# The routing tail of a mixer: where the power, the second half of a projection, the routing and y's rows stand

**Trace summary.** One profiled execution on the slowest core, in us unless ns is written; L12 is line 12 of the kernel. 1 busy time (PEld: TensorE's weight loads), 2 busy tenths in 40 slices (PEclk: granted clock), 3 DMA queues, 4 the chain that ended last, 5 costly groups with the idle time before them and its releaser, 6 DMA issues. The chain is left out here.

```text
span 2744.3 us, 39163 instructions
## 1 busy us (share of the span) xinstructions
PE 2494.5 (91%) x12218; PEld 1996.1 (73%) x12219; DVE 1705.5 (62%) x2646; ACT 1368.1 (50%) x1846; POOL 270.3 (10%) x360
## 2 busy tenths in 40 slices
PE   6899999989863999999999999999999999995597
PEld 5566777767652777878877878798879988973365
DVE  6566543344335887766778767766766667663565
ACT  3344454453112666655656665655655556552222
POOL 1111011010122000000000000000000000001131
PEclk9999999989875999999999999999999999997698
DMA  3064414435325899876869696966876669674641
GB/s 119 8 197 145 148 54 139 146 97 190 112 49 188 321 357 352 298 271 218 320 251 362 231 340 219 345 217 223 308 262 219 224 224 320 210 247 160 200 159 63
DMA packets 336791, 584.05 MB, mean 213 GB/s; under 512 B 17576, under 2 KB 114344, under 8 KB 336656
## 3 DMA queue, kind: packets, MB, share of 16 engines
q1 hardware_dynamic: 310000, 497.88, 52.2%
q0 software_dynamic: 16192, 47.11, 5.3%
q10 hardware_dynamic: 10528, 38.15, 3.8%
HBM read 496.53 MB, written 86.56 MB: 212 GB/s over the span
## 5 line engine op out<-in xcount | busy, mean ns | idle before, releaser
L1553 DVE TENSOR_TENSOR e_lo<-e_raw,e_hi 128x2048 fp32r<-128x2048 f32 x346 | 790.7, 2287 | 183.7 <-ACT e_hi L1383 183.4
L1383 ACT ACTIVATE e_hi<-e_raw 128x2048 fp32r<-128x2048 f32 x346 | 659.5, 1912 | 184.5 <-PE e_prod L1321 90.9
L1281 PE MATMUL e_prod<-e_xT,e_hi 128*128 128x448 f32 x1456 | 486.5, 385 | 1.7 <-ACT e_y L1410 1.7
L1283 PE MATMUL e_prod<-e_xT,e_lo 128*128 128x224 f32 x1664 | 410.5, 267 | 0.0
L1259 PE MATMUL e_prod<-e_hi,e_xT 128*128 128x512 f32 x1216 | 399.3, 400 | 0.0
L1283 PEld LDWEIGHTS e_prod<-e_xT,e_lo 128*128 128x128 f32 x1664 | 326.2, 196 | 6.1 <-issue 2.1
L1281 PEld LDWEIGHTS e_prod<-e_xT,e_hi 128*128 128x128 f32 x1456 | 283.3, 195 | 22.1 <-ACT e_y L1410 5.0
L1259 PEld LDWEIGHTS e_prod<-e_hi,e_xT 128*128 128x128 f32 x1216 | 232.2, 191 | 55.5 <-issue 2.2
L1259 PE MATMUL e_prod<-e_lo,e_xT 128*128 128x512 f32 x608 | 243.1, 400 | 1.7 <-issue 1.7
L1321 PE MATMUL e_prod<-e_hi,e_act_hi 128*128 128x512 f32 x568 | 229.5, 404 | 0.0
L1321 PE MATMUL e_prod<-e_hi,e_act_lo 128*128 128x512 f32 x568 | 224.1, 395 | 0.0
(11 more groups left out here) (313 smaller groups left out, 3847.2 us busy)
## 6 DMA issues: line engine op xcount, KB each, us to landing
e_raw<-in_w_e_dram SPq DMA_DIRECT2D x384, 1024.0 KB, 9.9
scratch_y<-m_zeros SPq DMA_DIRECT2D x23, 2048.0 KB, 10.6
scratch_y<-e_y ACTq DMA_DIRECT2D x32, 512.0 KB, 8.3
m_w_raw<-in_w_in_dram SPq DMA_DIRECT2D x24, 512.0 KB, 4.4
scratch_y<-e_y ACTq DMA_DIRECT2D x13, 384.0 KB, 9.5
m_prob<-in_x_dram SPq DMA_DIRECT2D x8, 512.0 KB, 4.0
m_w_raw<-in_w_out_dram SPq DMA_DIRECT2D x8, 512.0 KB, 4.2
m_kT<-in_x_dram SPq DMA_DIRECT2D x8, 512.0 KB, 4.1
```

The source lines that it names most:

```text
L1281: nc.tensor.matmul(out[:, :, 0:BR], w_hi[:, k, cols], xT[:, kk, :, :], start=kk == 0, stop=False)
L1283: ins = nc.tensor.matmul(out[:, 1, 0:BR], w_lo[:, k, cols], xT[:, kk, 0, :], start=False, stop=False)
L1383: nc.scalar.activation(hi[c % (AHEAD + 1)][:, :, :], raw[c % RAW][:, :, :], ACT.Copy).then_inc(s("hi"), 1)
L1553: nc.vector.tensor_tensor(lo[slot][:, :, :], raw[c % RAW][:, :, :], hi[slot][:, :, :].bitcast(F32), ALU.subtract).then_inc(s("lo"), 1)
```

**Old kernel.**

- time, median of 3 runs: 2738.93 us (2737.03 to 2739.26)
- the profiled execution: 2746.03 us, its span 2744.3 us
- mixer's projections (first to last): 622.3 to 795.1 us
- second-half adds of tiles 3, 4, 5 begin: 693.36, 724.34, 748.34 us
- experts' numbers (table) written: 835.64 to 836.12 us
- first work of VectorE after the barrier: 853.00 us
- first expert matmul: 878.25 us
- from one projection matmul to the next: 0.23 us at the full clock, 0.43 us at the half clock
- turning, routing and counting on TensorE, a step: 748.14 to 751.51 us
- TensorE busy, granted clock, 622 to 644 us: 22.00 of 22.00 us, 1.00
- TensorE busy, granted clock, 730 to 750 us: 15.36 of 20.00 us, 0.80
- TensorE busy, granted clock, 810 to 830 us: 12.17 of 20.00 us, 0.50
- TensorE busy over the whole span: 91%

**Reference program.**

```python
h = h + hybrid_mixer(rms_norm(h, g_attn), ...)      # ends in: mixed @ w_out
xn = rms_norm(h, g_moe)
logits = xn @ w_router + b_router
top_vals, top_idx = lax.top_k(logits, 4)
gates = softmax(top_vals)
# tokens are sorted by expert; each expert works on its rows in blocks
y = lax.map(expert_block, ...)                      # swiglu experts
h = h + sum over the 4 choices of gate * y[row of the choice]
h = h + sigmoid(rms_norm(h, g_ple) @ w_ple_gate) * (p @ w_ple_proj)
return rms_norm(h, g_final)
```

**Change tried.** Four things are moved. The squares of h, their mean and the power of tile t are now done in step t's own turn, ahead of GpSimd's scatters and of VectorE's `put`, where they came at the start of the next turn and, on GpSimd, behind the scatters. The second half of a projection goes to a PSUM bank of its own (a bank of `score[1]`) from tile 3 on, when attention's scores are done. On TensorE `route` and `count` come ahead of `turn_h`. y's row numbers are computed by VectorE at the start of the expert phase, so `onehot`, `place`, `first`, `pass_start`, and with them `tokens` and `lists_i`, live in SBUF until the kernel's end; the wait for the scatters moves from GpSimd's end of the mixer to just before its first fetch in the expert phase. Besides, one comparison of 128x4x32 takes the place of four of 128x32 (`onehot`), `chosen_sum` is updated first in `put`, and the shares of the last two tiles are taken after the table's spread.

```diff
@@ -205,6 +204,12 @@
 
         def bank(i):
             return first_banks[i] if i < len(first_banks) else proj[:, :]
+
+        OWN_BANK = NG - OUT
+
+        def out_bank(t, n):
+
+            return score[1][:, 0:HALF] if n and t >= OWN_BANK else proj[:, :]
 
         def bank_read(eng, i):
 
@@ -494,8 +499,6 @@
             nc.scalar.activation(lam_e[:, :], lam_s[:, :], ACT.Exp).then_inc(s("lam_s"), 1)
             copy_v(5)
             for n in range(LAST_STEP):
-                if 0 <= n - OUT - 1 < NT:
-                    square_h(n - OUT - 1)
                 if n >= 1 and n - 1 < NG:
                     copy_probT(n - 1, 0)
                 if n < NG:
@@ -524,6 +527,9 @@
                     copy_mix(n - 3)
                 if 0 <= n - OUT - 1 < NT:
                     store_hn(n - OUT - 1)
+                if 0 <= n - OUT < NT:
+                    square_h(n - OUT)
+                if 0 <= n - OUT - 1 < NT:
                     copy_hT(n - OUT - 1)
                 if 0 <= n - OUT - 2 < NT:
                     gate(n - OUT - 2)
@@ -578,8 +584,8 @@
                     cos_part(i)
                 if n + 1 < NG and not is_diff(n + 1):
                     diagonal(n + 1)
-                if 0 <= n - OUT - 1 < NT:
-                    t = n - OUT - 1
+                if 0 <= n - OUT < NT:
+                    t = n - OUT
                     pool.wait_ge(s("h_mean"), t + 1)
                     nc.gpsimd.tensor_tensor(h_rstd[:, t % 2:t % 2 + 1], h_rstd[:, t % 2:t % 2 + 1], g["minus_half"][:, 0:1],
                                             ALU.pow).then_inc(s("h_rstd"), 1)
@@ -593,7 +599,6 @@
                         nc.gpsimd.indirect_dma_start(
                             out=dram["lists"], out_offset=bass.IndirectOffsetOnAxis(ap=lists_i[:, t, k:k + 1], axis=0),
                             in_=tokens[:, t:t + 1], in_offset=None).then_inc(s("scattered"), 16)
-            pool.wait_ge(s("scattered"), 16 * NT * TOPK)
 
         @block.tensor
         def _(pe):
@@ -685,10 +690,14 @@
                 pe.wait_ge(s("probT"), turn_no(last, maps(last) - 1) + 1)
                 if b + 2 > NG - 1:
                     pe.wait_ge(s("mix"), b)
+                    pe.wait_ge(s("hT"), b + 2 - OUT)
                 nc.tensor.transpose(turned[:, 0, :], o_row[b % 2][:, :], ident[:, :]).then_inc(s("o_turned"), 1)
 
             def project_out(t, n):
-                if n:
+                if n and t >= OWN_BANK:
+                    pe.wait_ge(s("max1"), NG)
+                    pe.wait_ge(s("h1"), 2 * t)
+                elif n:
                     pe.wait_ge(s("h1"), 2 * t + 1)
                 else:
                     pe.wait_ge(s("stage_lo"), t + 1)
@@ -703,7 +712,7 @@
                             pe.wait_ge(s("place_read"), t - 3)
                 for k in range(KD):
                     for j, (a, w) in enumerate(((w_hi, x_hi), (w_hi, x_lo), (w_lo, x_hi))):
-                        ins = nc.tensor.matmul(proj[:, :], a[t % 2][:, k, :], w[:, k, n * HALF:(n + 1) * HALF],
+                        ins = nc.tensor.matmul(out_bank(t, n), a[t % 2][:, k, :], w[:, k, n * HALF:(n + 1) * HALF],
                                                start=k == 0 and j == 0, stop=k == KD - 1 and j == 2)
                 ins.then_inc(s("out"), 1)
 
@@ -717,7 +726,7 @@
                 ins.then_inc(s("h_turned"), 1)
 
             def route(t):
-                pe.wait_ge(s("h1"), min(2 * t + 6, 2 * NT))
+                pe.wait_ge(s("h1"), min(2 * t + (6 if t + 2 < OWN_BANK else 5), 2 * NT - 1))
                 if t + 2 >= NT and t:
                     pe.wait_ge(s("logits"), t)
                     if t > 1:
@@ -789,8 +798,6 @@
                     turn_row(n - 3)
                 if 0 <= n - OUT < NT:
                     project_out(n - OUT, 1)
-                if 0 <= n - OUT - 1 < NT:
-                    turn_h(n - OUT - 1)
                 if n == OUT + 2:
                     pe.wait_ge(s("w_r"), 80)
                     pe.wait_ge(s("iota"), 3)
@@ -798,6 +805,8 @@
                     route(n - OUT - 2)
                 if 0 <= n - OUT - 3 < NT:
                     count(n - OUT - 3)
+                if 0 <= n - OUT - 1 < NT:
+                    turn_h(n - OUT - 1)
             pe.wait_ge(s("place_read"), NT)
             pe.wait_ge(s("spread"), 1)
             nc.tensor.matmul(proj[:, 0:3 * NPASS], ones[0:NPASS, :], spread[0:NPASS, :, :].rearrange("p a n -> p (a n)"),
@@ -943,7 +952,7 @@
                     elif t == 0:
                         dve.wait_ge(s("negc_d"), 24)
                 at = slice(n * HALF, (n + 1) * HALF)
-                nc.vector.tensor_tensor(h1[t % 2][:, at], proj[:, :], x_again[:, at], ALU.add).then_inc(s("h1"), 1)
+                nc.vector.tensor_tensor(h1[t % 2][:, at], out_bank(t, n), x_again[:, at], ALU.add).then_inc(s("h1"), 1)
 
             def mean_h(t):
                 dve.wait_ge(s("h_ssq"), t + 1)
@@ -965,10 +974,10 @@
             def put(t):
                 oh = onehot[:, t, :, :]
                 dve.wait_ge(s("place_read"), t + 1)
+                nc.vector.tensor_tensor(chosen_sum[:, :], chosen_sum[:, :], chosen[t % 2][:, :], ALU.add).then_inc(s("chosen_sum"), 1)
                 own.step(nc.vector.tensor_tensor(place_e[:, :, :], oh, n_tmp[:, :].unsqueeze(1).broadcast_to([P, TOPK, E_]), ALU.mult))
                 settle(dve, s)
                 own.step(nc.vector.tensor_reduce(place[:, t, :], place_e[:, :, :], AX.X, ALU.add))
-                nc.vector.tensor_tensor(chosen_sum[:, :], chosen_sum[:, :], chosen[t % 2][:, :], ALU.add).then_inc(s("chosen_sum"), 1)
                 own.step(nc.vector.scalar_tensor_tensor(row_no[:, :], top_f[t % 2][:, 0:TOPK], float(T), place[:, t, :], ALU.mult, ALU.add))
                 nc.vector.tensor_copy(lists_i[:, t, :], row_no[:, :]).then_inc(s("lists"), 1)
 
@@ -996,8 +1005,8 @@
                 own.step(nc.vector.max_index(top_i[:, :], top[t % 2][:, :], logits[:, :]))
                 nc.vector.tensor_scalar(neg_top[t % 2][:, :], top[t % 2][:, 0:1], -1.0, None, ALU.mult).then_inc(s("neg_top"), 1)
                 own.step(nc.vector.tensor_copy(top_f[t % 2][:, :], top_i[:, :]))
-                for k in range(TOPK):
-                    own.step(nc.vector.tensor_scalar(onehot[:, t, k, :], experts[:, :], top_f[t % 2][:, k:k + 1], None, ALU.is_equal))
+                own.step(nc.vector.tensor_tensor(onehot[:, t, :, :], experts[:, :].unsqueeze(1).broadcast_to([P, TOPK, E_]),
+                                                 top_f[t % 2][:, 0:TOPK].unsqueeze(2).broadcast_to([P, TOPK, E_]), ALU.is_equal))
                 settle(dve, s)
                 nc.vector.tensor_reduce(chosen[t % 2][:, :], onehot[:, t, :, :].rearrange("p k e -> p e k"), AX.X, ALU.add
                                         ).then_inc(s("chosen"), 1)
@@ -1049,8 +1058,6 @@
             for n in range(LAST_STEP):
                 if n >= 3 and n - 3 < NG and is_diff(n - 3):
                     row_mean(n - 3)
-                if 0 <= n - OUT - 1 < NT:
-                    mean_h(n - OUT - 1)
                 if n < NG:
                     maximum(n, 0)
                     maximum(n, 1)
@@ -1092,10 +1099,12 @@
                     read_place(n - OUT - 3)
                 if 0 <= n - OUT - 2 < NT:
                     choose(n - OUT - 2)
-                if 0 <= n - OUT - 3 < NT - 1:
+                if 0 <= n - OUT < NT:
+                    mean_h(n - OUT)
+                if 0 <= n - OUT - 3 < NT:
                     put(n - OUT - 3)
+                if 0 <= n - OUT - 3 < NT - 2:
                     share(n - OUT - 3)
-            put(NT - 1)
             own.step(nc.vector.tensor_scalar(n_pass[:, :], counts[:, :], 0.0, None, ALU.is_gt))
             for b in range(1, -(-T // BR)):
                 own.step(nc.vector.scalar_tensor_tensor(n_pass[:, :], counts[:, :], float(b * BR), n_pass[:, :], ALU.is_gt, ALU.add))
@@ -1115,16 +1124,11 @@
             own.step(nc.vector.tensor_scalar(tab[:, 1:2], tab[:, 1:2], float(E_ * T), None, ALU.min))
             nc.vector.tensor_tensor(spread[:, :, :], ident[:, 0:NPASS].unsqueeze(1).broadcast_to([P, 3, NPASS]),
                                     tab[:, :].unsqueeze(2).broadcast_to([P, 3, NPASS]), ALU.mult).then_inc(s("spread"), 1)
+            share(NT - 2)
             share(NT - 1)
             dve.wait_ge(s("tabled"), 1)
             own.step(nc.vector.tensor_copy(g["table"][:, 0:3 * NPASS], proj[0:1, 0:3 * NPASS]))
             own.step(nc.vector.tensor_copy(g["table"][:, 3 * NPASS:], pass_end[0:1, E_ - 1:E_]))
-            own.step(nc.vector.tensor_tensor(big, onehot[:, :, :, :].rearrange("p t k e -> p (t k) e"),
-                                             pass_start[:, :].unsqueeze(1).broadcast_to([P, NT * TOPK, E_]), ALU.mult))
-            settle(dve, s)
-            own.step(nc.vector.tensor_reduce(first[:, :, :].rearrange("p t k -> p (t k)"), big, AX.X, ALU.add))
```

(38 more changed lines are left out.)

**Outcome.** New time over old: 0.9859, so faster.

The kernel takes 2699.59 us (median of 4 runs, 2698.47 to 2704.14) where it took 2739.1 us (2737.03 to 2741.5): a ratio of 0.9859, with a 95% interval of 0.9842 to 0.9876, or 39.5 us less. The two profiled executions differ by more, 2744.3 to 2697.0 us of span, because the profiled one of before was 6.9 us above its kernel's median.

A forecast was written before the change was run, and what follows sets the result against it. The prediction took a chain of waits through VectorE, GpSimd and TensorE, not work, to bound the mixer's last steps. Steps of 35 us and a tail of 12 us summed to 47 us, nearly all expected in the total: 2691 us, range 2674 to 2707.

The forecast's parts named there:

- one chain: Mixer's last steps: mean, power behind four scatters, scaling, adds, then idle TensorE bound the 24.0 us step; VectorE lost 23.4 us.
- the second half's own bank and the order of TensorE's work together: Mixer's late steps: half 1 in its own bank and route before turning take away about 1.5 us more per step.
- Four steps: Mixer's last four steps: 27 us from three late ones and 8 us from the one before them, 35 us less.
- The step before the late ones: Mixer step that took 31 us, with a wait of 5.3 us and half clock: 8 us less.
- Each late step: Mixer's three last steps: 15 us each in place of 24, 9 us less each, 27 us together.
- The tail: Behind the mixer's last projection: table some 10 us earlier, last scatter 9 us earlier, barrier freed; 12 us counted, not more.
- the barrier no longer waits for the scatters or for the 3 us of y's rows: Mixer's end: the barrier, which let VectorE go after 13.8 us, is freed of both; part of the 12 us counted there.
- The rival: TensorE at 1.2 GHz through all projections, 27 us a step, scatters' landing swallows the tail's gain: 2749 us; slower: chance 0.03.

**Why the prediction was right, and where its steps missed.**

**The main cause is the place of the power.** The prediction said that one chain bounds the mixer's late steps (a step is the time from the second-half add of one token tile to that of the next): mean on VectorE, power on GpSimd behind four scatters, scaling of h and adds on VectorE, then TensorE. That held. With squares, mean and power moved alone, the kernel took 2707.2 us, 30.2 us below the 2737.3 us of before on the same chip, of the 39.5 us that the whole change brought. VectorE's waits for the power, 23.4 us in the kernel before, fell to 0.7 us there as in the changed kernel. TensorE's clock came along: from 690 to 730 us it was granted 1.00 in the changed kernel in place of 0.76, with TensorE busy 39.4 of 40 us in place of 33.9. In one late step of the kernel before, TensorE stood idle for 4.5 us up to 739.86 us, and then ten projection matmuls stood 0.43 us apart and not 0.23 us, which cost 2 us more. (The Trainium skill, "TensorE: Matmul & The Clock Gate", Part 1, has the half clock as what follows idle time. The trace agrees: matmuls stood 0.43 us apart after the idle time, 0.23 us before it.)

**How large it is depends on what stands beside it.** With the power put back behind the scatters in the changed kernel, and all else as changed, it took 2712.1 us: 13 us worse than the changed kernel, and still 25 us better than before. The 13 us is low because the changed kernel loses 6 us in its last two steps to another wait, for the load of x's rows, which the run with the late power did not have. Against the changed kernel with two buffers for that load, 2690.2 us, the late power costs 22 us. So the power's place is worth 30 us alone and 13 to 22 us beside the rest.

**The own bank brings less, and a third part was not tested apart.** The prediction put the second half's own bank and the order of TensorE's work together at about 1.5 us a step. With the power moved alone the late steps took 17.8, 16.5 and 17.7 us, and with the whole change, where x's rows did not hold it up, 14.3 us: about 3 us a step. The bank alone took 7 us from each of the last two steps and nothing from the two before, 14.4 us in all, because there TensorE stands before attention's row, which VectorE makes behind the scaling of h. With the power ahead, taking the bank away cost 6 us to the median, 8 us by the ratios. The parts overlap: alone they bring 30.2 and 14.4 us, and both with everything else 39.5. But with the bank and all the rest except the power's place it was 25 us, 11 us more than with the bank alone. What brings these is not shown. The order is the likely part (routing and counting ahead of turning h): with the bank alone TensorE idled 0.56 us ahead of a projection for VectorE's read of the places, at a granted clock of 0.90 and 16.6 us a step; with the rest, and the power still late, it did not idle in the last two steps, at 1.00 and 14.2 to 14.4 us. (The Trainium skill, "Perfetto Trace Analysis", section "Matmuls", says that independent matmul groups should go through different PSUM banks, so that evacuation and the next group overlap. The last two steps of the run with the bank alone agree, 16.6 us for 23.5; the two before them show that another wait between the groups takes the benefit away.)

**Four steps: 35 us forecast, 34.2 us found, and that they fit so well is luck.** The step before the late ones was taken from 31 to 23 us; it went to 18.4. Each late step was put at 15 us; they took 14.9, 17.7 and 16.8 us. The two misses are near 5 us each, in opposite directions. The one in the last two steps, 4.5 us, has a cause that the prediction did not see: shorter steps leave the load of x's rows, which may only start when the last add has read its one buffer, too little time. VectorE waited 3.3 and 7.8 us for it, TensorE stopped for 2.5 us and was granted 0.59 of its clock in the 5 us from 741 us on. With two buffers for these rows the kernel took 2690.2 us and the last two steps 14.3 us each. But one buffer does not always cost this: with y's row numbers put back into the mixer, and one buffer, the last two steps took 14.3 and 14.2 us and the kernel 2692.3 us. VectorE waited 4.4 us for the load at most, and TensorE did not stop for the add. Why the load came sooner there was not found. The median landing time of these loads had grown from 3.3 us before to 11.4 us in the changed kernel; that the stores and loads crowd each other in shorter steps is likely (the DMA engines' mean busy share from 690 to 730 us rose from 0.39 to 0.90), but was not tested apart.

**The tail: 12 us forecast, 10.8 us to the table found, and nothing behind it.** From the last add to the table of the experts' passes 40.8 us became 30.0 us, as reckoned (10 us). 4.5 us of that came with the power moved alone (36.3 us); the rest needs the other parts. The step that failed is "the barrier no longer waits for the scatters or for the 3 us of y's rows", for which 2 us more had been counted. From the table to the first expert matmul it took 42.1 us before and 42.3 us after, and with y's row numbers and the scatters' wait put back into the mixer 39.2 us, like three other runs without them there (39.0 to 39.5 us). Two things cancel. VectorE's release behind the barrier came 2.2 us sooner behind the table (14.7 us in place of 16.9). But the 3 us of y's row numbers now stand behind the barrier, ahead of the first expert's b1, so release to first matmul became 27.6 us in place of 25.2 us. And leaving out the wait did not free the barrier from the scatters: SyncE's first issue came 12.2 to 15.5 us behind the last scatter in the four traces without an explicit wait, 13.8 to 17.4 us in the four with one.

**The size.** Forecast were 2691 us and 48 us less (the terms add up to 47), measured 2699.6 us and 39.5 us less, inside the range of 2674 to 2707 us. The traces' stretches gave 47.3 us, nearly the sum of the prediction, but that is luck in part: the profiled execution of before was 6.9 us slower than its kernel's median. About 3.6 us of that lie between table and first expert matmul (42.1 us, where two kernels with the same code there took 38.5 us); where the other 3 us lie was not found. The rival, half clock through all projections and no gain in the tail, did not happen. (Two of its numbers are a little off: 48 matmuls at 0.43 us take 20.6 us and not 20.4, and three steps of 27 us in place of 24 make 2748 us of 2739, not 2749.)

**What to carry to other kernels.**

When an in-order engine has a tiny operation that another engine's next work waits for, and a batch of slow issues that nobody waits for soon, put the tiny one first: here 0.6 us of power behind 5 us of scatters cost 30 us in the kernel before, and 13 to 22 us beside the other parts of the change, for it also held attention's rows and the adds, and TensorE's clock was lower. A second bank helps only where nothing else between the two groups waits for the same late engine. Parts of a change that remove the same wait do not add up, so try each alone and take each out of the whole. And when steps become a third shorter, look at each single-buffered load whose start hangs on the step's end: here it took 6 us of two steps in one trace, and hardly anything in another trace of nearly the same code.

**What the runs showed of the hardware that was not expected.**

- At the barrier at the mixer's end VectorE was idle for 10.2 to 14.7 us over eight traces, and this differed by over 3 us between kernels with the same instructions there (14.7 and 11.4 us, 13.8 and 10.2 us). In the traces of before and after no data packet moved in that time but the last scatters' own, which were over within 2 us of the last issue, while the landing by the semaphore (median of the last two scatters) stood at 9.8 to 13.5 us behind the issue in the seven traces that show it.
- Leaving out GpSimd's explicit wait for the scatters did not let the barrier come much before their landing: SyncE went on about 2 us behind that landing without the wait (2.0, 1.7 and 2.5 us in three traces), about 4 us with it (4.0 in three of four, 3.5 in the other). That the barrier itself waits for them is what this looks like; it was not isolated. (The Trainium skill, "Perfetto Trace Analysis", section "DMA Instruction — SWDGE (GPSIMD)", says that the profiled end of such an instruction is the end of descriptor generation and not of the movement. The trace agrees: 0.96 us of instruction, 9.8 us at least to landing.)
